# Two transformer blocks in one kernel: the recurrent branch in one pass, a merge from split parts, and a tail taken bank by bank

## The diff under test

It has three parts. In the first merge, all four weight blocks of a round are split, and so are the attention's and the delta rule's outputs; the gates come ahead of the projections, and the first three expert loads wait for the merge's end. In the recurrence all eight heads have one pass: two inverses of four heads each (`LATE` and `EARLY`) run interleaved, the fillers are gone, and one loop carries eight states. At the end the last two blocks of the down projection are done bank by bank, and three of the four token blocks get their norm ahead of the fourth.

```diff
-        splits = [n for n in where if n[0] in ("qk", "v", "g", "z", "o") or (n[0] == "m" and n[2] >= 2)]
+        splits = list(where)
         turn_of = {n: k for k, n in enumerate(splits)}
...
+        def split_tile_from(pe, out, w, off, high, low):
+            high_w, low_w = w
+            for dc in range(DC):
+                wh, wl = (r32(v[:, dc, off:off + P]) for v in (high_w, low_w))
+                pe.matmul(out, wh, r32(high[dc]), start=(dc == 0), stop=False)
+                pe.matmul(out, wh, r32(low[:, dc, :]), start=False, stop=False)
+                mm = pe.matmul(out, wl, r32(high[dc]), start=False, stop=(dc == DC - 1))
             return mm
...
+        OTL = at(M_DYN, AH, T)
+        OTH = [at(M_DYN + (14336 if h < 4 else 10240) + T * h, T) for h in range(AH)]
+        OGL = OG
+        OGH = [at(M_DYN + (23552 if h < 6 else 25600) + T * h, T) for h in range(GH)]
+
+        def attention_high_act(act, s):
+            act.wait_ge(*count("ot_back", 16))
+            act.activation(r32(half_at(M_DYN + 14336 - 2048 * s, 0)), half_at(M_DYN, s), ACT.Copy).then_inc(sem("ot_high"), 1)
+
+        def attention_low_pool(pool, s):
+            pool.wait_ge(*count("ot_high", s + 1))
+            o = half_at(M_DYN, s)
+            pool.tensor_tensor(r32(o), o, rounded(half_at(M_DYN + 14336 - 2048 * s, 0)), ALU.subtract).then_inc(sem("ot_low"), 1)
+
+        def group_high_act(act, q):
+            act.wait_ge(*count("z_og", 2 * q + 2))
+            act.activation(r32(at(M_DYN + (23552, 24576, 25600, 28672)[q], 2, T)), OG[:, 2 * q:2 * q + 2, :], ACT.Copy)\
+                .then_inc(sem("og_high"), 1)
+
+        def group_low_pool(pool, q):
+            pool.wait_ge(*count("og_high", q + 1))
+            o = OG[:, 2 * q:2 * q + 2, :]
+            pool.tensor_tensor(r32(o), o, rounded(at(M_DYN + (23552, 24576, 25600, 28672)[q], 2, T)), ALU.subtract)\
+                .then_inc(sem("og_low"), 1)
...
         def merge_pe(pe):
             for k in range(4):
-                for m in range(4):
-                    (await_slot if m < 2 else await_split)(pe, ("m", k, m))
+                for m in (2, 3, 0, 1):
+                    await_split(pe, ("m", k, m))
+                    if k == 0 and m == 3:
+                        pe.wait_ge(*count("z_scaled", GH))
                     if k == 0 and m == 0:
-                        pe.wait_ge(*count("ot_back", 16))
-                        pe.wait_ge(*count("z_scaled", GH - 2))
+                        pe.wait_ge(*count("ot_low", 2))
                     if k == 0 and m == 1:
-                        pe.wait_ge(*count("z_og", GH))
-                    if k:
-                        pe.wait_ge(*count("mg_done", 4 * (k - 1) + (2, 4, 2, 4)[m]))
+                        pe.wait_ge(*count("og_low", 4))
+                    if k and m >= 2:
+                        pe.wait_ge(*count("mg_scaled", 4 * (k - 1) + 2 * (m - 1)))
+                    if k and m < 2:
+                        pe.wait_ge(*count("mg_done", 4 * (k - 1) + 2 * (m + 1)))
                     for j in range(2):
-                        out = PS[:, 2 * m + j, :]
+                        out, w = PS[:, 2 * m + j, :], parts_of(("m", k, m))
                         if m < 2:
-                            mm = feature_tile(pe, out, slot_of(("m", k, m)), P * j, (OT2, OG)[m])
+                            mm = split_tile_from(pe, out, w, P * j, (OTH, OGH)[m], (OTL, OGL)[m])
                         else:
-                            mm = split_tile(pe, out, parts_of(("m", k, m)), P * j, HTL)
+                            mm = split_tile(pe, out, w, P * j, HTL)
                         mm.then_inc(sem("mg_proj"), 1)
...
             for k in range(4):
-                if k:
-                    split_act(act, ("m", k, 2))
-                split_act(act, ("m", k, 3))
-                for m in (2, 3):
-                    if m == 3 and k == 3:
-                        split_act(act, ("o", 0))
+                for m in (2, 3, 0, 1):
+                    split_act(act, {2: ("m", k, 3), 3: ("m", k, 0), 0: ("m", k, 1)}.get(m, ("m", k + 1, 2) if k < 3 else ("o", 0)))
+                    if k == 0 and m == 2:
+                        for q in range(4):
+                            group_high_act(act, q)
...
                     for j in range(2):
-                        dve.wait_ge(*count("mg_proj", 8 * k + 4 + 2 * m + j + 1))
+                        dve.wait_ge(*count("mg_proj", 8 * k + 2 * m + j + 1))
                         if k:
                             dve.wait_ge(*count("mg_done", 4 * (k - 1) + 2 * m + j + 1))
                         dve.tensor_tensor(MG_T[:, 2 * m + j, :], PS[:, 4 + 2 * m + j, :], RSB, ALU.mult).then_inc(sem("mg_scaled"), 1)
+                for m in range(2):
                     for j in range(2):
                         dve.wait_ge(*count("mg_tanh", 4 * k + 2 * m + j + 1))
+                        dve.wait_ge(*count("mg_proj", 8 * k + 4 + 2 * m + j + 1))
                         dst = MT[:, 2 * k + j, :] if m == 0 else MG_N[:, j, :]
...
-            for k in range(4):
-                for m in (2, 3):
+            attention_low_pool(pool, 0)
+            split_pool(pool, ("m", 0, 2))
+            attention_low_pool(pool, 1)
+            split_pool(pool, ("m", 0, 3))
+            split_pool(pool, ("m", 0, 0))
+            for q in range(4):
+                group_low_pool(pool, q)
+            split_pool(pool, ("m", 0, 1))
+            for k in range(1, 4):
+                for m in (2, 3, 0, 1):
                     split_pool(pool, ("m", k, m))
             split_pool(pool, ("o", 0))
...
-        FREE = ((("z_og", GH), ("z_silu", GH)), (("mg_proj", 26),), (("mg_proj", 32),), (("out_proj", 12),),
+        FREE = ((("mg_proj", 30),), (("mg_proj", 30),), (("mg_proj", 30),), (("out_proj", 12),),
                 (("out_proj", 16),), (("out_proj", 16),), (("out_proj", 16),), (("out_proj", 16),), (("ro_logits", 1),))
...
+        def half_lane(l, heads, XT, corner, wide, W, big, bank):
+            return dict(l=l, PT=SCO[:, 0, heads, :], XT=XT, bank=bank, forward=True,
+                        X16=at(wide, 16, 32), X32=at(wide, 16, 32),
+                        C32=(at(corner + 256, 16, HALF), grid(PS[:, bank + 3, 0:256], 16)),
+                        C16=at(corner, 16, HALF), tmp=PS[:, bank + 2, 0:256], U4=at(corner, 16, 32), U5=at(corner, 16, 32),
+                        XT32=at(wide + 512, 16, 32), W=at(W, 16, HALF), LT=at(big, HG, T),
+                        X64=at(big, 16, 64), U6=at(big + 1024, 16, 64))
+
+        LATE = half_lane(2, slice(HG, 2 * HG), at(B2 + 21504, HG, T), B2 + 14336, B2 + 19456, B2 + 27648, M_RING, 0)
+        EARLY = half_lane(3, slice(0, HG), SELECT2, B2 + 14848, B2 + 20480, B2 + 27904, M_RING + 2048, 4)
...
+        def inverse2_pe(pe):
+            f, b, sel = LATE, EARLY, select_rows(SELECT2)
+            for i in range(20):
+                unit_scores_pe(pe, i)
+            pe.wait_ge(*count("iv_sel2", 1))
+            for p in range(8):
+                inv_rows_pe(pe, f, 0, sel, p)
+                if p == 0:
+                    pe.wait_ge(*count("iv_c16_2", 1))
+                hat_turn_pe(pe, p)
+                if p < 3:
+                    for i in range(20 + 4 * p, 24 + 4 * p):
+                        unit_scores_pe(pe, i)
+                if p >= 5:
+                    inv_rows_pe(pe, b, 0, sel, p - 5)
+            pe.wait_ge(*count("t_tok", 12))
+            inv_rows_pe(pe, b, 0, sel, 3)
+            inv_u4_pe(pe, f, 0)
+            inv_rows_pe(pe, b, 0, sel, 4)
+            inv_rows_pe(pe, b, 0, sel, 5)
+            inv_x4_pe(pe, f, 0)
+            inv_rows_pe(pe, b, 0, sel, 6)
+            inv_rows_pe(pe, b, 0, sel, 7)
+            inv_u5_pe(pe, f, 0)
+            inv_u4_pe(pe, b, 0)
+            inv_x5_pe(pe, f, 0)
+            inv_x4_pe(pe, b, 0)
+            inv_u6_pe(pe, [f], 0)
+            inv_u5_pe(pe, b, 0)
+            inv_x6_pe(pe, [f], 0)
+            inv_x5_pe(pe, b, 0)
+            inv_u6_pe(pe, [b], 0)
+            inv_x6_pe(pe, [b], 0)
+
...
+        def inverse2_dve(dve):
+            f, b = LATE, EARLY
+            dve.wait_ge(*count("t_bonus_sum", 4))
+            dve.tensor_copy(bon, grid(PS[:, 5, 0:TC * H2], TC)).then_inc(sem("t_bon"), 1)
+            dve.wait_ge(*count("t_tok", 4))
+            dve.wait_ge(*count("t_ends_exp", 3))
+            for i in range(20):
+                unit_mask_dve(dve, i)
+            inv_start_dve(dve, f, 0)
+            inv_small_dve(dve, f, 0)
+            for p in range(3):
+                inv_step_dve(dve, f, 0, 2 * p)
+                inv_step_dve(dve, f, 0, 2 * p + 1)
+                for i in range(20 + 4 * p, 24 + 4 * p):
+                    unit_mask_dve(dve, i)
+            for i in range(6, 10):
+                inv_step_dve(dve, f, 0, i)
+            inv_start_dve(dve, b, 0)
+            inv_small_dve(dve, b, 0)
+            for i in range(10, 15):
```

(256 more changed lines are left out.)

193 lines of the change are left out of this document (81 added, 112 removed), and 82 rows, old and new, of the table CHAINS.

## What the kernel has to compute

```python
# first block: the merge
merged = jax.nn.sigmoid(gate_a) * ya + jax.nn.sigmoid(gate_g) * yg
x = x + jnp.einsum('bsd,de->bse', merged, w_out[l])
...
# second block: the recurrent mix, 8 heads of 64
def step(state, inp):
    r_t, w_t, k_t, v_t, aa_t, bb_t = inp
    sa = jnp.einsum('bhij,bhj->bhi', state, aa_t)
    state = (state * w_t[:, :, None, :] + sa[..., None] * bb_t[:, :, None, :]
             + v_t[..., None] * k_t[:, :, None, :])
    y = jnp.einsum('bhij,bhj->bhi', state, r_t)
    return state, y
...
# second block: the end
hf = rms_norm(x, pre_ffn_g[l])
u = jnp.square(jax.nn.relu(hf @ w_up[l])) @ w_down[l]
x = x + rms_norm(u, post_ffn_g[l])
```

## Where the time went without the edit

| | |
|---|---|
| time, median of 3 | 2878.84 us (2876.41 to 2880.3) |
| the profiled execution's own time | 2878.79 us |
| its span | 2877.0 us |
| mean granted TensorE clock | 0.971 |
| TensorE matmul busy | 2626.2 us (91%) |
| VectorE busy | 982.3 us (34%) |
| ScalarE busy | 723.9 us (25%) |
| GpSimd busy | 605.7 us (21%) |
| moved by DMA | 559.36 MB |

### Profiler output for the unedited kernel

One profiled execution on the slowest core, in us unless ns is written; L12 is line 12 of the kernel. 1 busy time (PEld: TensorE's weight loads), 2 busy tenths in 40 slices (PEclk: granted clock), 3 DMA queues, 4 the chain that ended last, 5 costly groups with the idle time before them and its releaser, 6 DMA issues.

```text
span 2877.0 us, 34074 instructions
## 1 busy us (share of the span) xinstructions
PE 2626.2 (91%) x14331; PEld 1711.4 (59%) x14331; DVE 982.3 (34%) x1724; ACT 723.9 (25%) x1218; POOL 605.7 (21%) x185
## 2 busy tenths in 40 slices
PE   8999979879999999888988898888889899999998
PEld 7766767777657643333323333256667766788886
DVE  3257856753121311011011110133494522360332
ACT  3257633523112110000100100033442212421212
POOL 3300644623113000000000000031121122344342
PEclk9999979979999999999999999999999999999999
DMA  4301113104225799999999999953010033333231
GB/s 162 117 16 60 61 57 118 59 2 146 84 78 204 285 406 428 428 428 428 428 428 429 428 428 429 427 208 121 30 33 16 14 112 103 110 97 101 90 101 73
DMA packets 131044, 559.36 MB, mean 194 GB/s; under 512 B 7320, under 2 KB 88672, under 8 KB 103272
## 3 DMA queue, kind: packets, MB, share of 16 engines
q1 hardware_dynamic: 130056, 551.28, 48.7%
q0 software_dynamic: 864, 6.29, 0.6%
HBM read 547.01 MB, written 10.54 MB: 194 GB/s over the span
## 4 chain that ended last, share of the span: by engine, by line
PE 71%; DMA 13%; DVE 9%; ACT 4%; issue 2%; POOL 1%; DVEq 0%; SPq 0%; ACTq 0%; POOLq 0%
DMA S<-in_w_up 11%; PE PS L612 8%; PE PS L614 8%; PE PS L613 8%; PE PS L2216 7%; PE PS L2183 7%; PE PS L602 4%; PE PS L2166 2%; PE PS L3435 2%; PE PS L3437 2%; PE PS L3438 2%; PE PS L3273 2%; PE PS L2227 1%; DMA S<-in_w_down 1%; PE PS L633 1%
## 5 line engine op out<-in xcount | busy, mean ns | idle before, releaser
L2183 PE MATMUL PS<-S 128*64 128x512 f32 x2048 | 457.1, 596 | 72.5 <-DMA S<-in_w_up 67.9
L612 PE MATMUL PS<-r_block,r_block 128*128 128x512 f32 x1040 | 419.0, 403 | 7.1 <-POOL r_block L2539 5.2
L613 PE MATMUL PS<-r_block,r_block 128*128 128x512 f32 x1040 | 405.9, 390 | 0.0
L614 PE MATMUL PS<-r_block,r_block 128*128 128x512 f32 x1008 | 393.6, 390 | 0.0
L2183 PEld LDWEIGHTS PS<-S 128*64 128x64 f32 x2048 | 140.8, 137 | 379.5 <-issue 247.1
L2539 POOL TENSOR_TENSOR r_block<-S,r_block 128x2048 fp32r<-128x2048 f32 x55 | 257.9, 4690 | 484.5 <-ACT r_block L2527 475.8
L492 POOL TENSOR_TENSOR r_block<-S,r_block 128x2048 fp32r<-128x2048 f32 x40 | 183.3, 4582 | 551.0 <-ACT r_block L484 329.4
L2216 PE MATMUL PS<-S 128*64 128x512 f32 x1024 | 225.6, 597 | 6.2 <-DMA S<-in_w_down 3.0
L612 PEld LDWEIGHTS PS<-r_block,r_block 128*128 128x128 f32 x1040 | 195.8, 188 | 56.3 <-issue 10.9
L613 PEld LDWEIGHTS PS<-r_block,r_block 128*128 128x128 f32 x1040 | 196.0, 188 | 44.9 <-issue 5.8
L2412 POOL TENSOR_TENSOR S<-S 128x1024 f32<-128x1024 f32 x4 | 9.5, 2390 | 973.5 <-DVE S L2400 973.5
(11 more groups left out here) (491 smaller groups left out, 3758.7 us busy)
## 6 DMA issues: line engine op xcount, KB each, us to landing
S<-in_w_gate SPq DMA_DIRECT2D x64, 2048.0 KB, 18.0
S<-in_w_up SPq DMA_DIRECT2D x64, 2048.0 KB, 21.0
S<-in_w_down SPq DMA_DIRECT2D x64, 2048.0 KB, 25.6
S<-in_w_in SPq DMA_DIRECT2D x57, 1024.0 KB, 5.3
S<-in_w_up SPq DMA_DIRECT2D x16, 1024.0 KB, 5.5
S<-in_w_down SPq DMA_DIRECT2D x16, 1024.0 KB, 4.9
S<-decay_rows SPq DMA_DIRECT2D x8, 1024.0 KB, 7.1
S<-in_w_out SPq DMA_DIRECT2D x8, 1024.0 KB, 5.2
```

Source lines behind the costliest of these rows:

```text
L612: pe.matmul(out, wh, r32(HT[:, dc, :]), start=(dc == 0), stop=False)
L613: pe.matmul(out, wh, r32(low[:, dc, :]), start=False, stop=False)
L614: mm = pe.matmul(out, wl, r32(HT[:, dc, :]), start=False, stop=(dc == DC - 1))
L2183: mm = pe.matmul(PS[c * CAP:(c + 1) * CAP, 2 + 2 * m + g, :], XE[:, 2 * q + r, e * CAP:(e + 1) * CAP], w[:, r, 1024 * g + 512 * c:1024 * g ...
```

## On the chip

Change in run time: -1.0%.

The changed kernel takes 2848.3 us (median of 4, 2845.92 to 2853.84) against 2879.6 us before, a ratio of 0.9898 with an interval of 0.9881 to 0.9915: 31 us less, where 65 were forecast. The profiled execution took 2850.35 us and has a span of 2848.5 us, 28.5 us less than before.

A forecast was written before the change was run, and what follows sets the result against it. The prediction had TensorE set the time in the first merge, and TensorE and VectorE waiting in turns in the inverses. Sum: 2878.8 - 22 - 34 - 8.5 = 2814 us, 8 times in 10 between 2797 and 2836.

The forecast's parts named there:

- the three terms of the sum: Predicted gains: first merge 22 us, recurrence 34 us, tail 8.5 us, taken from 2878.8 us.
- a good part of TensorE's time in the inverses is filler that the change removes: Recurrence: of TensorE's 88 busy us in the two inverses' 103 us, a good part is removable filler.
- two interleaved inverses take about 70 us: Recurrence: both inverses, 103 us before, interleave to about 70 us, not 52, since busy times add.
- the unlikely other side: Without filler, lower clock through inverse and state loop, late merge splits, gains given back: 2890 us; slower 0.01.
- Its 118 us for the recurrence: Inverses and state loops in one pass take 118 us in place of 152, 34 less.
- The state loops: Recurrence: eight heads need the same products, TensorE busy 48 of 49 us, only some waits go: about 47 us.
- The first merge: Splitting the other half of the products saves 5.7 us in each of four rounds, 22.8 us, counted as 22.
- The price of a split tile: First merge: three records of 0.23 us per product, 0.68 us, against 0.86 us for an f32 tile.
- the extra splits hide: First merge: extra splits on ScalarE and GpSimd run beside 10.9 us of matmuls per weight block and should hide.
- the expert loads move forward with the merge: Behind the first merge: expert loads, released by the output projection, come earlier as the merge does.
- The tail: Kernel's end: three of four token blocks finish under the last matmuls; about 8.5 us of 18.6 us go.
- What it leaves: Tail: one addition of 0.65 us, three updates of 1.2 us, last weighting, last update of 1.3 us, store.

## Afterwards

### Why the prediction was wrong

The kernel got 31 us faster, from 2879.6 to 2848.3 us, and not 65. The direction was right, and the three terms of the sum were each too large. In the two profiled executions 28.5 us were gained, 36 fewer than the sum of 64.5: the recurrence fell short by 19 us (15 in it, and 4 for the bonus products that it moved ahead of itself), the first merge by 10, the tail by 5, and the other stages, put at nothing, took 2.5.

**The main cause of what was gained** is one pass over eight heads in place of two passes over four: the recurrence takes 137 us in place of 156. It comes from scores and rows, 46.3 us in place of 65.4; what the state loops gave (3.8 us) the joins to 32, 64 and 128 and the gates behind took back. About 4 of these 19 us are the bonus products, which only moved. For the rest the trace fits one lane's work filling the other's waits: VectorE was busy for 43.6 of the 65.4 us and is busy for 37.9 of the 46.3. No run took this apart further. The first merge brings 12 us more and the tail 4.

**The main cause of what was missing** lies in the recurrence, and there it is TensorE's clock: a run on the old order shows the effect, and in the new order its size is in part an estimate. The step that failed reads: a good part of TensorE's time in the inverses is filler that the change removes, and two interleaved inverses take about 70 us. The fillers were not free to remove. With the fillers alone taken out of the old kernel, and its two passes kept, it took 2919.6 us against 2882.3 for the old kernel beside it (ratio 1.0134, 1.0090 to 1.0177): the granted clock was 0.50, the lower level of 1.2 GHz, in both state loops, which took 40.5 and 40.0 us in place of 25.1 and 24.2. The new order escapes most of that but not all. Its clock is 0.50 for 27 us of the joins and for the first 5 us of the state loop; a step of 64 products takes 2.08 us in one of the two interleaved inverses, ahead of the fall, and 3.63 us in the other, behind it. The inverses took 86 us, not 70, and the joins alone 39.7 us where the two old ones had taken 37.5 with their fillers. The prediction named the lower clock, but as the unlikely other side and not as a term of its sum. (Its 118 us for the recurrence are also 1 more than its 70 and 47.)

With the fillers out on both sides, the old order takes 193.8 us and the new one 137.1. Of these 56.7 us, 35 are in the state loops (80.5 and 45.5 us), where the old order stays at the lower clock and the new one comes back from it; 18 are in scores and rows and 5 in the joins (44.5 and 39.7 us), and the gates take 1 back. So the 37.5 us that the fillers were worth in the old order are not what their removal costs in the new one.

How much the lower clock costs in the new order is shown only in part. With 36 fillers put into the two inverses the kernel took 2841.9 us, 6 us less, and the recurrence 131.4 us in place of 137.2: the state loop then began at the full clock and took 41.3 us for 45.5. The inverses themselves stayed at 84.7 us, since the clock still fell in the middle of the joins and the fillers there took time of their own. But TensorE's products without the fillers took 59.9 us of them, against 71.3 us in the kernel without fillers. An estimate from these figures: of the 16 us by which the inverses missed 70, some 11 are products stretched by the lower clock; and TensorE was idle for 14.7 of the 86 us, so that 60 and 15 make 75 mostly at the higher clock, still 5 more than predicted. What the joins would take at the full clock with nothing put in was not shown.

The Trainium skill, "TensorE: Matmul & The Clock Gate", section "What's actually happening", says that the array is throttled by default and that activity releases it. The fillers ahead of the joins agree: with them the clock was 0.96 over scores and rows and 1.00 from there to the middle of the joins, where it had been 0.88 and 0.85. The state loops of the old order without fillers do not, and there the measurement decides: TensorE was busy for 39.5 of 40.5 us and stayed at 0.50 throughout.

**The state loops** were put at 47 us and took 45.5, with the last gate products inside. The size held, though 5 of these us ran at the lower clock, which the prediction did not count. The sum for the recurrence also left out that the bonus products moved ahead of the first score, which comes 4.2 us later. Put between the scores they brought nothing back in time (2849.9 us); other places were not tried.

**The first merge** was put at 22 us and brought 12.3 up to the router's products. The price of a split tile was right: from the second round on TensorE has no gap. The step that failed is that the extra splits hide. The load of the attention output, 2 MB, was moved up beside that of the low parts, which took 13.4 us to land in place of 8.3. TensorE waited 3.5 us, and the 16 products behind the wait ran at the lower clock for a while and took 6.5 us in place of 3.8. Then it waited 2.0 and 1.6 us for splits on GpSimd. The 3.5, 2.7, 2.0 and 1.6 us come to 9.8 us, and 9.7 us were missing. With the load issued later again and the first gate block split first, the stage was 4.7 us shorter: the wait for the load and the slow products were gone, and 3.7 us of waits for GpSimd were left. Some 1.4 us went to the clock there, which was 0.95 over the first round's 36 us in place of 1.00. GpSimd works without a break from 696.9 to 716.6 us, and VectorE's steps with two inputs in SBUF stretch beside it: 0.68 and 0.75 us alone, 2.37 to 4.98 us beside a GpSimd split, each ending within 0.6 us of the end of one. So the gated outputs come late: ScalarE waits 5.4 us for the last of them, GpSimd then 6.0 us for ScalarE, and TensorE 1.6 us for GpSimd. This fits the Trainium skill, "SBUF — State Buffer", section "Who interferes with whom", by which the two engines' shared port pair is held by one instruction at a time; no run here took the overlap away. That the expert loads move forward with the merge held: the experts end 11.1 us sooner, after 1.6 us lost in the router and 1.3 in the experts.

**The tail** was put at 8.5 us and brought 3.7. What it leaves was right (10 us; 10.3 measured). The term of before was misread: the chain of waits turns from TensorE to VectorE at 2858.4 us, and the prediction took that for the last matmul. The last matmul ended at 2863.0 us. The first additions already ran under the last matmuls, so the old tail was 14.0 us and not 18.6.

### What to carry to other kernels

Fillers that look like waste may be holding the clock for the stage behind them: before counting their removal as a gain, take them out alone and read the granted clock by stage. An interleaving pays where two engines wait for each other in turns (here some 15 us of 65), and less where the products are small and TensorE is the one that works (the joins, 44.5 to 39.7 us, without fillers in both). Where the chain of waits leaves an engine, look up that engine's own last instruction in the timeline before calling it its end. When a load is moved up, look at what else lands in that time, and count with a wait of TensorE also the products behind it that run at the lower clock.

### What the runs showed of the hardware

A state loop can run at the lower clock from end to end although TensorE is hardly idle. In the old order without fillers both loops did so (39.5 of 40.5 us and 39.0 of 40.0 us busy, clock 0.50). In the new order the loop without fillers comes back to the full clock some 5 us after its start. With fillers in the loop and in the inverses, which was meant to help, the profiled loop took 81.7 us at 0.50 with 80.8 us of it busy, and the four executions took 2836.4 to 2888.5 us, so the same program can end either way. What decides it is open: these loops are full of products with 64 columns, and no run here varied that alone.

A wait of TensorE can cost nearly twice its length: behind one of 3.5 us the granted clock was 0.50 for some 3 us, and 16 products took 6.5 us in place of 3.8.

A VectorE step of 0.75 us took 4.93 us beside a GpSimd split. A load of 2 MB issued beside another 2 MB made that other one land 5 us later, and a stage that the change did not aim at waited for it.
